# A leaner norm chain in the projection stream, and the neighbourhood attention's first inputs read back before the projection ends

### What is the reference?

```python
def rmsnorm(x, g):
    xf = x.astype(jnp.float32)
    y = xf * lax.rsqrt(jnp.mean(xf * xf, axis=-1, keepdims=True) + EPS)
    return (y * g.astype(jnp.float32)).astype(x.dtype)

def modulate(h, shift, scale):
    return h * (1 + scale) + shift
...
    for i in range(DEPTH):          # DEPTH = 2, D_MODEL = 1024, SEQ = 1024, CTX_LEN = 256
        ...
        hl = modulate(rmsnorm(xl, g_mix_pre[i]), m_l[0], m_l[1])
        hc = modulate(rmsnorm(xc, g_mix_pre[i]), m_c[0], m_c[1])
        if i % 2 == 0:
            yc, yl = mixer_na_gla(hc, hl, w_in_ab[j], ...)   # projection h @ w_in, then attention || gated linear attention
        else:
            yc, yl = mixer_swa(hc, hl, w_in_c[j], ...)
        xl = xl + m_l[2] * rmsnorm(yl @ w_out[i], g_mix_post[i])
        hl = modulate(rmsnorm(xl, g_ffn_pre[i]), m_l[3], m_l[4])
        xl = xl + m_l[5] * rmsnorm(conv_ffn(hl, ...), g_ffn_post[i])
```

### What was edited?

The sum of squares of chains 1 to 4 moves from DVE to GpSimd, with two buffers of its own (`sq`). The scale is folded into DVE's normalising instruction (a scalar_tensor_tensor), ScalarE adds the shift and writes the high part at once, and DVE makes the low part in one instruction; before it was DVE, ScalarE, DVE, GpSimd. Chains 1 and 2 are spread over more jobs: `means` of chain 1 stands behind job 3 (was 2), of chain 2 behind job 14 (was 10), and one block is normalised per job. The last four results of the projection are stored by SP. Attention's first keys, queries and values get tiles of their own that lie over the dead context/window area, and SP loads them in the outer phase. The first bias is loaded in four parts, one for each tile of queries, each with its own semaphore.

```diff
     width = [CTXN, HALF_N, HALF_N, WIN, OUTER]
-    stream = [1, 0, 0, 0, 0]
     CHAINS = len(width)
     S, W = start_of["slots"], start_of["window"]
-    square_at = [[], [1] * 4 + [2] * 4, [9] * 4 + [10] * 4, [S] * KD, [S + 6] * KD]
-    means_at = [None, 2, 10, S, S + 6]
-    bcast_at = [None, 3, 11, S + 1, S + 7]
-    norm_at = [[], [4, 4, 5, 5, 6, 6, 7, 7], [12, 12, 13, 13, 14, 14, 15, 15], [S + 2] * 4 + [S + 3] * 4, [W, W, W + 1, W + 1, W + 2, W + 2, W + 3, W + 3]]
-    x_load_at = {10: [(2, 0)], 11: [(2, 1)], 12: [(2, 2)], 13: [(2, 3)], 18: [(3, 0)], 19: [(3, 1)], 20: [(3, 2)], 21: [(3, 3)],
+    square_at = [[], [0, 0, 1, 1, 2, 2, 3, 3], [9, 9, 11, 11, 13, 13, 14, 14], [S] * KD, [S + 6] * KD]
+    means_at = [None, 3, 14, S, S + 6]
+    bcast_at = [None, 4, 15, S + 1, S + 7]
+    norm_at = [[], [5 + d for d in range(KD)], [16 + d for d in range(KD)], [S + 2] * 4 + [S + 3] * 4, [W, W, W + 1, W + 1, W + 2, W + 2, W + 3, W + 3]]
+    x_load_at = {12: [(2, 0)], 14: [(2, 1)], 16: [(2, 2)], 18: [(2, 3)], 23: [(3, 0)], 25: [(3, 1)], 27: [(3, 2)], 29: [(3, 3)],
                  S + 8: [(4, 0), (4, 1)], S + 9: [(4, 2), (4, 3)]}
...
         hf = [sb(f"{name}_hf{r}", [P, HALF_N]) for r in range(3)]
+        sq = [sb(f"{name}_sq{r}", [P, HALF_N]) for r in range(2)]
...
         stored, base = net.stored, [16 * n for n in net.stores]
-        net.stores = [n + len(range(r, J, 4)) for r, n in enumerate(net.stores)]
+        LAST = J - 4
+        net.stores = [n + len(range(r, LAST, 4)) for r, n in enumerate(net.stores)]
+        last_stored = sem("last_stored")
...
+        def add_square(eng, c, d):
+            n, here = c * KD + d, total[:, 0:width[c]]
+            eng.wait_ge(sq_s, n + 1)
+            if d:
+                eng.wait_ge(summed, n)
+                eng.tensor_tensor(here, here, sq[d % 2][:, 0:width[c]], ALU.add).then_inc(summed, 1)
+            else:
+                if c:
+                    eng.wait_ge(ss_mm, c)
+                eng.tensor_copy(here, sq[0][:, 0:width[c]]).then_inc(summed, 1)
 
...
+                sp.wait_ge(mm, start_of["outer"])
+                for r in range(4):
+                    sp.wait_ge(stored[r], base[r] + 16 * len(range(r, W + QUERY_BLOCKS, 4)))
+                for t, src in zip(net.na_first, na_inputs(net, 0)):
+                    sp.dma_start(t[:], src).then_inc(net.na_first_in, 16)
+                for j in range(LAST, J):
+                    store(sp, j).then_inc(last_stored, 16)
+                sp.wait_ge(last_stored, 16 * (J - LAST))
 
...
                 def squares(c, d):
+                    n = c * KD + d
                     x_loaded(act, c, d)
-                    if d >= 3:
-                        act.wait_ge(summed, c * KD + d - 2)
-                    elif c:
-                        h_split(act, c - 1, KD - 1)
-                        h_split(act, c - 1, KD - 2)
-                    act.activation(hf[d % 3][:, 0:width[c]], x_of(c, d), ACT.Square).then_inc(sq_s, 1)
-
-                def modulate(c, d):
-                    n = c * KD + d
-                    act.wait_ge(tn_s, n + 1)
-                    if c == 0:
-                        if d >= 3:
-                            h_split(act, 0, d - 3)
-                        else:
-                            act.wait_ge(summed, KD)
-                    src = xc[:, d, :] if c == 0 else hf[d % 3][:, 0:width[c]]
-                    act.activation(hf[d % 3][:, 0:width[c]], src, ACT.Identity, scale=net.scale[:, 0, 0, d, stream[c]:stream[c] + 1],
-                                   bias=net.shift[:, 0, 0, d, stream[c]:stream[c] + 1]).then_inc(hf_s, 1)
+                    if n >= 2:
+                        act.wait_ge(summed, n - 1)
+                    act.activation(sq[d % 2][:, 0:width[c]], x_of(c, d), ACT.Square).then_inc(sq_s, 1)
+
+                def context_high(d):
+                    act.wait_ge(tn_s, d + 1)
+                    act.activation(c_hi[:, d, :], xc[:, d, :], ACT.Identity, scale=net.scale[:, 0, 0, d, 1:2],
+                                   bias=net.shift[:, 0, 0, d, 1:2]).then_inc(hi_s, 1)
+
+                def high(c, d):
+                    act.wait_ge(tn_s, c * KD + d + 1)
+                    if c in over_dead:
+                        act.wait_ge(mm, over_dead[c])
+                    act.activation(into[c][0][:, d, :], hf[d % 3][:, 0:width[c]], ACT.Identity, bias=net.shift[:, 0, 0, d, 0:1]).then_inc(hi_s, 1)
 
...
                 def normalise(c, d):
                     if not d:
                         dve.wait_ge(bc, c + 1)
-                    if c and d >= 3:
+                    if c == 0:
+                        dve.tensor_tensor(xc[:, d, :], xc[:, d, :], ps_root[:, 0:CTXN], ALU.mult).then_inc(tn_s, 1)
+                        return
+                    if d >= 3:
                         h_split(dve, c, d - 3)
-                    elif c:
-                        dve.wait_ge(summed, KD * (c + 1))
-                    to = xc[:, d, :] if c == 0 else hf[d % 3][:, 0:width[c]]
-                    dve.tensor_tensor(to, x_of(c, d), ps_root[:, 0:width[c]], ALU.mult).then_inc(tn_s, 1)
-
-                def high(c, d):
-                    n, h = c * KD + d, hf[d % 3][:, 0:width[c]]
-                    dve.wait_ge(hf_s, n + 1)
-                    if c in over_dead:
-                        dve.wait_ge(mm, over_dead[c])
-                    dve.tensor_copy(into[c][0][:, d, :], h).then_inc(hi_s, 1)
-                    if c == 0 and d % 2:
-                        dve.wait_ge(hi_s, n + 1)
-                        dve.tensor_tensor(into[0][1][:, d, :], h, into[0][0][:, d, :].bitcast(F32), ALU.subtract).then_inc(lo_d, 1)
+                    else:
+                        h_split(dve, c - 1, KD - 3 + d)
+                    dve.scalar_tensor_tensor(hf[d % 3][:, 0:width[c]], xt[:, d, 0:width[c]], net.scale[:, 0, 0, d, 0:1], ps_root[:, 0:width[c]], ALU.mult, ALU.mult)\
+                       .then_inc(tn_s, 1)
+
+                def low_part(c, d):
+                    dve.wait_ge(hi_s, c * KD + d + 1)
+                    dve.scalar_tensor_tensor(into[c][1][:, d, :], hf[d % 3][:, 0:width[c]], net.shift[:, 0, 0, d, 0:1], into[c][0][:, d, :].bitcast(F32),
+                                             ALU.add, ALU.subtract).then_inc(lo_d, 1)
+
+                def context_low(d):
+                    h = hf[d % 3][:, 0:CTXN]
+                    if d >= 3:
+                        h_split(dve, 0, d - 3)
+                    dve.tensor_scalar(h, xc[:, d, :], net.scale[:, 0, 0, d, 1:2], net.shift[:, 0, 0, d, 1:2], ALU.mult, ALU.add).then_inc(hf_s, 1)
+                    if d % 2:
+                        dve.wait_ge(hf_s, d + 1)
+                        dve.wait_ge(hi_s, d + 1)
+                        dve.tensor_tensor(c_lo[:, d, :], h, c_hi[:, d, :].bitcast(F32), ALU.subtract).then_inc(lo_d, 1)
 
...
                     low(t + 2)
                     for c in range(1, CHAINS):
-                        for d in due(square_at, c, t):
-                            add_squares(c, d)
                         if t - 1 == means_at[c]:
                             mean_squares(c)
-                        here = due(norm_at, c, t)
-                        for d in here:
+                        for d in due(norm_at, c, t - 1):
+                            if d == due(norm_at, c, t - 1)[-1]:
+                                low_part(c, d)
+                        for d in due(norm_at, c, t):
                             normalise(c, d)
-                            if d > here[0]:
-                                high(c, d - 1)
-                        if here:
-                            high(c, here[-1])
+                            if d > due(norm_at, c, t)[0]:
+                                low_part(c, d - 1)
...
-                def low_part(c, d):
-                    pool.wait_ge(hi_s, c * KD + d + 1)
-                    pool.tensor_tensor(into[c][1][:, d, :], hf[d % 3][:, 0:width[c]], into[c][0][:, d, :].bitcast(F32), ALU.subtract).then_inc(lo_p, 1)
-
...
+                def context_low(d):
+                    pool.wait_ge(hf_s, d + 1)
+                    pool.wait_ge(hi_s, d + 1)
+                    pool.tensor_tensor(c_lo[:, d, :], hf[d % 3][:, 0:CTXN], c_hi[:, d, :].bitcast(F32), ALU.subtract).then_inc(lo_p, 1)
 
...
-                        for d in due(norm_at, c, t):
-                            low_part(c, d)
-                    store(t)
+                        for d in due(square_at, c, t):
+                            add_square(pool, c, d)
+                    if t < LAST:
+                        store(pool, t).then_inc(stored[t % 4], 16)
                 for r in range(4):
-                    pool.wait_ge(stored[r], base[r] + 16 * len(range(r, J, 4)))
-
+                    pool.wait_ge(stored[r], base[r] + 16 * len(range(r, LAST, 4)))
+
+
+
...
+def na_inputs(net, g):
+
+    rows = slice(g * P, (g + 1) * P)
```

(68 more changed lines are left out.)

### What did one profiled run look like?

One profiled execution on the slowest core, in us unless ns is written; L12 is line 12 of the kernel. 1 busy time (PEld: TensorE's weight loads), 2 busy tenths in 40 slices (PEclk: granted clock), 3 DMA queues, 4 the chain that ended last, 5 costly groups with the idle time before them and its releaser, 6 DMA issues. The chain is left out here.

```text
span 1650.2 us, 25266 instructions; the slowest of 8 cores (1633.5 to 1650.2 us)
## 1 busy us (share of the span) xinstructions
PE 1387.4 (84%) x9964; PEld 1244.3 (75%) x9964; DVE 800.9 (49%) x1520; ACT 632.6 (38%) x1157; POOL 342.2 (21%) x378
## 2 busy tenths in 40 slices
PE   4779999985798658858879999999998984977968
PEld 1678889863566335548879999999998883767967
DVE  1576426313354286555676445556336642644421
ACT  1455224213455354225545333344344531523310
POOL 0253304102110202221231111011333131501100
PEclk9789999996999669979989999999999997988989
DMA  9557335418960636656234222233545445426974
GB/s 274 183 193 242 115 115 188 145 66 275 310 238 12 224 121 219 204 180 229 93 116 128 87 84 78 83 121 117 170 151 134 159 155 160 151 61 203 313 261 148
DMA packets 117830, 268.45 MB, mean 163 GB/s; under 512 B 11904, under 2 KB 64544, under 8 KB 117584
## 3 DMA queue, kind: packets, MB, share of 16 engines
q1 hardware_dynamic: 89104, 213.81, 40.9%
q10 hardware_dynamic: 21840, 33.03, 6.1%
q0 software_dynamic: 6768, 19.99, 3.3%
HBM read 242.08 MB, written 24.72 MB: 162 GB/s over the span
## 5 line engine op out<-in xcount | busy, mean ns | idle before, releaser
L2853 PE MATMUL body_ps<-body_region,body_w_hi 128*128 128x388 f32 (+1 forms) x2496 | 535.1, 317 | 33.0 <-DVE body_w_lo L2970 18.0
L2853 PEld LDWEIGHTS body_ps<-body_region,body_w_hi 128*128 128x128 f32 x2496 | 414.9, 194 | 36.3 <-DVE body_w_lo L2970 20.4
L2853 PE MATMUL body_ps<-body_region,body_w_lo 128*128 128x388 f32 (+1 forms) x1248 | 357.7, 316 | 0.0
L1536 PE MATMUL proj_ps<-proj_area,proj_w_hi 128*128 128x512 f32 (+2 forms) x1040 | 259.0, 348 | 10.3 <-DVE proj_w_lo L1611 5.6
L2853 PEld LDWEIGHTS body_ps<-body_region,body_w_lo 128*128 128x128 f32 x1248 | 225.8, 193 | 0.0
L1536 PEld LDWEIGHTS proj_ps<-proj_area,proj_w_hi 128*128 128x128 f32 x1040 | 186.6, 196 | 30.5 <-issue 11.2
L2970 DVE TENSOR_TENSOR body_w_lo<-body_w_raw,body_w_hi 128x1024 fp32r<-128x1024 f32 (+1 forms) x132 | 160.2, 1215 | 77.5 <-ACT body_w_hi L2875 77.5
L1536 PE MATMUL proj_ps<-proj_area,proj_w_lo 128*128 128x512 f32 (+2 forms) x520 | 169.6, 346 | 0.0
L2875 ACT ACTIVATE body_w_hi<-body_w_raw 128x1024 fp32r<-128x1024 f32 (+1 forms) x132 | 135.5, 1028 | 69.6 <-PE body_ps L2853 50.1
L3080 DVE SCALAR_TENSOR_TENSOR body_wide<-body_ps,pcol,body_wide 128x255 f32<-128x255 f32 (+1 forms) x176 | 89.3, 547 | 139.8 <-ACT body_wide L2950 138.5
L1611 DVE TENSOR_TENSOR proj_w_lo<-proj_w_raw,proj_w_hi 128x1024 fp32r<-128x1024 f32 x57 | 73.8, 1301 | 98.4 <-ACT proj_w_hi L1552 98.3
(11 more groups left out here) (339 smaller groups left out, 1954.8 us busy)
## 6 DMA issues: line engine op xcount, KB each, us to landing
body_w_raw<-in_w_up SPq DMA_DIRECT2D x60, 512.0 KB, 3.7
ring<-in_w_up SPq DMA_DIRECT2D x44, 512.0 KB, 5.2
gla_w_mod<-in_w_mod ACTq DMA_DIRECT2D x14, 1536.0 KB, 7.4
proj_w_raw<-in_w_a SPq DMA_DIRECT2D x41, 512.0 KB, 3.8
body_w_raw<-in_w_dn SPq DMA_DIRECT2D x32, 512.0 KB, 3.6
ring<-in_w_dn SPq DMA_DIRECT2D x16, 704.0 KB, 6.0
na_w_mod<-in_w_mod ACTq DMA_DIRECT2D x7, 1536.0 KB, 13.2
na_bias<-in_na_bias SPq DMA_DIRECT2D x8, 1280.0 KB, 16.5
```

The source lines that it names most:

```text
L1536: m = pe.matmul(ps[t % 3][:, at:at + n], wt[t % CUT_W][:, K * P:(K + 1) * P], h, start=(K == 0 and i == 0), stop=(K == KD - 1 and i == 2))
L2853: m = pe.matmul(at(j, s), wt[n % CUTS][:, w], h[s][:, K, :], start=(opens(t, K) and i == 0), stop=(shuts(t, K) and i == 2))
```

### What were the times without the change?

| | |
|---|---|
| timed, median of 3 (range) | 1666.89 us (1661.97 to 1667.63) |
| profiled execution: its time, its span | 1652.06 us, 1650.2 us |
| spans of the 8 cores | 1633.5 to 1650.2 us |
| busy share of the span: PE, DVE, ACT, POOL | 84%, 49%, 38%, 21% |
| projection stage, last store landed and attention's first load issued | 373.2 us from the start |
| PE in the stretch 200 to 360 us | busy all the time |

### What was predicted before the run?

The prediction took TensorE to set the pace from 160 to 360 us, with looser context jobs ahead and hand-over behind; 11 + 9 - 7 = 13 us gained gave 1654 us, range 1641 to 1665.

### Did it help?

Run time went up by 1.5%.

| | before | after |
|---|---|---|
| timed, median (range), 4 runs each | 1664.43 us (1651.79 to 1667.63) | 1684.86 us (1674.06 to 1687.52) |
| ratio, 95% interval | | 1.0152 (1.0108 to 1.0196) |
| profiled execution: time, span | 1652.06, 1650.2 us | 1683.71, 1681.6 us |
| spans of the 8 cores | 1633.5 to 1650.2 us | 1658.7 to 1681.6 us |
| PE, DVE, ACT, POOL busy | 84%, 49%, 38%, 21% | 84%, 47%, 38%, 20% |

The kernel is 1.5% slower by this ratio (the two medians in the table are 1.2% apart, which lies inside the interval). All ratios, and the medians given with the experiments, leave out executions in which one die showed a lower granted clock and the time was some per cent longer.

What follows compares the result with a forecast made beforehand.

Steps and rivals of the forecast that it cites:

- The context jobs: Projection's context jobs: four 20 us stretches lose 21 us in all; the change was to give 10 to 12 us back.
- DVE's load: Context jobs: DVE, 17.92 of 20 us busy while it normalises, was named as part of the 21 us loss.
- GpSimd's sums in the slots jobs: Chains 3 and 4: adds end at 14 us, job lasts 10.7; PE waits about 3 us twice, 6 to 9 us lost.
- The hand-over: Projection's last matmul to attention's first, 365.2 to 383.0 us: about 9 us of the 15 is kept.
- The strongest way to the other side: GpSimd's adds and the modulation's weights cancel the gains, 1670 us; no chance of its own, slower in general 0.05.
- Its first half: Projection: GpSimd's adds are slower beside its stores and hold up PE at all four sums; no separate size given.
- Its second half: Start of attention: the modulation's weights swallow the early start; no separate size given.
- The chance of 0.05 for slower: Whole kernel: slower 0.05, beside faster 0.72 and within half a per cent 0.23.
- 7 - 11 - 9 = -13: Whole kernel: 7 us lost in the slots jobs, 11 gained in the context jobs, 9 at the hand-over; 13 us faster.

### Why was the prediction wrong?

**The main cause, which was not seen.** The change was forecast at 1654 us and took 1684.86, a ratio of 1.0152 (1.0108 to 1.0196). The context jobs were forecast to gain 10 to 12 us and lost 20.3 (done at 176.64 us on core 7, before at 156.31). What failed is the step that took DVE's load (busy for 17.92 of 20 us while it normalises) for what holds the jobs up, so that less work on DVE and one block per job would give the time back. DVE's load did fall, to 10.73 of 20 us in the stretch 156 to 176 us of the changed kernel, and the jobs were still 4.56 us apart. They were held by a ring of waits between two half-idle engines: ScalarE makes the high part of a block only when DVE has normalised it, then evicts and splits the next weights; DVE, in its own order, takes the low part of those weights first and normalises the next block behind it. One round was 4.56 us with one block and 4.71 us before with two, against the 2.9 us that PE needs. Halving the blocks per job doubled the rounds from 8 to 16. When ScalarE's high part alone was put one job later, with the same instructions, the jobs came 2.88 us apart, the context jobs ended 21.8 us sooner (20.1 at the median of the eight cores) and the ratio fell to 0.9970. When two blocks were put into a job again, with the high part where the change has it, the round was 5.21 us, the context jobs ended 11.8 us sooner (6.7 at the median) and the ratio was 1.0064; they still ended 8.6 us (12.3 at the median) later than in the kernel before. So the doubled rounds are a part of the loss; the longer round of the new chain (5.21 us for two blocks, not 4.71) and GpSimd's sums of the first two chains, whose jobs with `means` took 3.4 us more, belong to the rest, which was not split further. The profile before already had the ring: ScalarE waited some 1.97 us for DVE in such a job, and the interval was 4.71 us.

**GpSimd's sums in the slots jobs: right mechanism, too small.** The forecast was that PE waits about 3 us twice and runs at low clock behind each wait, a loss of 6 to 9 us. It waited 5.3 and 2.9 us, and the two jobs that hold the waits grew by 14.0 us, 5.8 of them beside the waits, at a granted clock of 0.83. From the last context eviction to the last slots eviction the stage lost 11.6 us (101.1 us, before 89.5). With these sums back on DVE it took 90.1 us. The term was taken at 7 us and is 11.6. The sum was priced at 1.49 us for each of eight operations, in all 12; its adds measured 1.29 us at the median, so the price of one operation was not what was too low. In chain 3 ScalarE, which has two buffers for its squares, waited about 0.8 us for the sum before most of them; how much of the 5.3 us comes from this was not tried. For an addition of 128x512, GpSimd took 1290 ns and DVE 692, a factor of 1.9. The Trainium skill, GPSIMD Engine Reference, section 4.1 (Engine selection), puts two-input elementwise operations on GpSimd at about twice VectorE's time; this case's trace agrees.

**The hand-over: right, about as large as forecast.** SP as the storer of the last results and the inputs that are already there were forecast to keep 9 of 15 us. From the last eviction to the last scores they brought 18.3 us on core 7, 10.0 on core 3 and 11.7 at the median of the cores; put alone on the kernel before they gave a ratio of 0.9942, about 10 us. PE's longest wait for the modulation's weights is 5.5 us and was 6.2, so these weights did not swallow the early start.

**The strongest way to the other side** was told as adds on GpSimd that hold up PE at all four sums and weights that swallow the early start, 1670 us. Its first half came true: PE waited at all four sums, 22.1 us and not 9.1, and this is nearly half of the 31.9 us lost in the projection on core 7: 11.6 us in the slots jobs and some 3.4 in the context jobs. Its second half did not. The somewhat larger loss is the one that it does not name, the ring: with ScalarE's high part moved and the sums left on GpSimd the kernel is level with the kernel before. The chance of 0.05 for slower was far too small, since no rival about waits between ScalarE and DVE was weighed.

**The sum in measured terms** is 20.3 + 11.6 - 18.3 = 13.6 us on core 7 and 19.0 + 11.1 - 11.7 = 18.4 us at the median of the eight cores, where 7 - 11 - 9 = -13 was forecast. The medians of the timed executions differ by 20.4 us. What is left lies behind the attention, where no edit acts: 5.2 us at the median of the cores, 17.8 on core 7. There cores 6 and 7 show a lower granted clock between 1400 and 1550 us (0.66 to 0.77 and 0.64 to 0.78) than cores 0 and 3 (0.83 to 0.92) in the same execution. Three of the four timed executions have such a pair, and it sets their time (mean clock 0.897 to 0.905, all other cores 0.910 to 0.918); the fourth has none and took 1674.06 us. The kernel before has executions like it as well (one of 1670.96 us, its cores 0 and 1 at 0.899 and 0.904), so such a pair does not need the change; whether the change makes it more frequent is open.

### What carries over to other kernels?

Before work is spread over more iterations, follow one iteration round the engines that take part: where A waits for B inside an iteration and B waits for A in the next, the round costs its whole length however little each engine is busy, and more iterations with a bit of work each pay it more often. Such a ring is opened by letting one side consume what the other made an iteration earlier; here that was worth 20 us with the same instructions. When a reduction moves to a slower engine, its length should be compared with the time up to the instruction that waits for it, and the time lost at low clock after the wait belongs to its price.

Read stage marks on several cores. One core's difference can be the largest of the eight, as the 11.8 us on core 7 where the median was 6.7, and a stage that starts late takes over a part of the one ahead of it.

### What did the runs show of the hardware that was not expected?

Waits of 5.3 and 2.9 us on TensorE were each followed by a stretch at the lower of its two levels (1.2 and 2.4 GHz): behind them four matmuls took 2.05 us, later 1.07, and the granted clock was 0.83 over the 20 us around each wait and 1.00 between them. The two jobs grew by 7.6 and 6.4 us, so the time beside the waits was 2.4 us after the longer one and 3.5 after the shorter, 5.8 us in all beside 8.2 of waiting. The last store of the stage landed about as fast from either queue, 1.9 us when GpSimd issued it and 1.6 us when SP did, but the next stage's first load was issued 7.3 us behind the end of the last eviction with GpSimd as storer and 2.1 us behind it with SP. So most of the 5.2 us saved is not the transfer; which part of GpSimd's side it is was not tried.
